# Raw fp32 weights as the stationary operand for experts with more than 128 tokens

## The chip, the cores and the metric

The kernel runs on one core of a Trainium2 chip. The time is that of the device, in microseconds (us), for one execution. A core has TensorE (PE, matrix products; its weight loads are listed apart as PEld), VectorE (DVE), ScalarE (ACT), GpSimd (POOL), SyncE (SP, which here issues every transfer), and 16 DMA engines. SBUF is the on-chip memory with 128 partitions, PSUM the accumulators that TensorE writes: eight banks of 512 fp32 columns.

## The reference

A trunk of two layers over 256 tokens of 1024 features, in fp32. Layer 0 has differential and stick-breaking attention and a dense SwiGLU; layer 1 has a convolution module, a chunked attention and then the part that the change is about, eight experts of which each token uses two:

```
logits = t @ w_router                      # t: 256 x 1024, after an RMSNorm
top_vals, top_idx = top_k(logits, 2); gates = softmax(top_vals)
for e in range(8):
    out += combine[:, e] * ((silu(t @ w_gate[e]) * (t @ w_up[e])) @ w_down[e])
```

w_gate[e] and w_up[e] are 1024 x 3584, w_down[e] is 3584 x 1024. The eight experts have 352 MB of weights in all, each used once. How many tokens an expert gets depends on the data; the two counts of a token add up to 512 over the experts.

## The kernel before

**Split products.** TensorE takes an operand in a rounded type, fp32r, at one pass a column, and true fp32 at more. The kernel keeps fp32 accuracy by splitting a number into a high part (fp32r) and a low part (the rest): a*b is a_hi*b_hi + a_lo*b_hi + a_hi*b_lo. Tokens and weights are both split. For weights ScalarE makes the high part (`hi`, L483: `whi` from `raw`) and VectorE the low part (`lo`, L781: `wlo`), for 128 x 2048 numbers at a time.

**Units.** SyncE loads weights in units of 1 MB into a ring `raw` of six slots (L369, L370); `whi` and `wlo` are rings of three. SyncE reuses a slot of `raw` once `lo_done` says that VectorE has done with it. ScalarE reuses a slot of `whi` once `pe_half` says that TensorE has finished the unit before. An expert is 42 units (`JOB`): seven chunks (`EC`) of 512 hidden columns, each with two units of gate and two of up weights, then 14 units of down weights. `gm(j, u)` numbers unit u of expert j through the whole kernel.

**One pass per expert.** Each engine has a hardware loop over experts 0 to 6 and the same body once more for expert 7 (`each_expert`, L460); the body is unrolled over the 42 units. For each expert TensorE gathers its tokens with matrices of zeros and ones (`pick`, `twin`; `gather`, L1595, eight groups during the down units of the expert before, evacuated by ScalarE in `gathered`, L694) into `g_hi`, `g_lo`, stationary tiles of 128 features x 128 tokens. A token tile is the stationary operand, and a weight tile with 512 columns the moving one. Results stand with tokens in the rows. ScalarE applies SiLU to the gate bank (L711, L721, L739), VectorE multiplies by the up bank (L1143, L1146), TensorE turns the product over to get hidden features into rows (`turn_chunk`, L1679), ScalarE and VectorE split it into `ea_hi`, `ea_lo`. After the down units the result is split into `y_hi`, `y_lo`, and TensorE adds it to the tokens' places with a turned pick matrix (`scatter`, L1720, after unit 1 of the next expert); VectorE scales and adds (`add_outputs`, L1197).

**Classes.** The number of tokens gives the class (`cls_i`): 0 up to 64, 1 up to 128, 2 up to 192, 3 above. In class 0 the 128 columns of a tile hold high parts of the tokens in one half and low parts in the other (made by `twin`), so two matmuls give all three products, with a fold that adds the halves (`fold_gate`, L1671, for the gate; folded tiles in `turn_chunk`, L1695). Class 1 has one tile with three products. Class 2 has a whole tile with three products and a second one, folded, with two; class 3 has two whole tiles. In `products` (L1613) a unit of class 0 is 8 matmuls (L1618, L1633), one of class 1 is 12 (L1621 besides), one of class 2 is 20 (L1624 and L1630 besides). The test of the class is a branch within each unit.

## Time and profile before

| | |
|---|---|
| median of 3 runs | 1682.19 us (1681.84 to 1851.0) |
| the profiled execution's own time | 1679.45 us |
| its span, first to last instruction | 1677.6 us |
| TensorE busy | 1579.3 us, 94% |
| VectorE, ScalarE busy | 1180.6 us (70%), 1030.1 us (61%) |
| expert part, from the first pass to the end | about 524 to 1677 us |

Each engine runs its own instruction list and waits on semaphores for others, so a busy share tells little about what sets the time of a given stretch. The first 524 us (both attentions, the dense SwiGLU, the convolution and the routing) are the same code in both kernels except for a few small VectorE instructions of the routing. The rest are the eight passes.

### The profile page before, as it was taken

Reading aid. Unit: us, or ns where it says so; the run is one execution under the profiler, and the core shown is the slowest. Engines: PE = TensorE matmul, PEld = TensorE weight load, DVE = VectorE, ACT = ScalarE, POOL = GpSimd, SP = SyncE. Lnnn points to the kernel's source line nnn. Section 1 sums busy time; section 2 is a strip of 40 time slices with the busy share of each in tenths; the row PEclk is TensorE's granted clock in tenths of the full one; section 3 lists DMA queues with packets and bytes.
Section 4 is the critical chain, followed back from the end, with each engine's and each line's share of the span. In section 5 each row is a group of like instructions: output and inputs, shape, how many; then the busy total and the mean of one; then the engine's idle time right before and its main releaser. Section 6 shows DMA issues by size and latency. Waiting matters only on the chain.

```text
span 1677.6 us, 21509 instructions
## 1 busy us (share of the span) xinstructions
PE 1579.3 (94%) x7183; PEld 1251.7 (75%) x7184; DVE 1180.6 (70%) x971; ACT 1030.1 (61%) x959; POOL 29.4 (2%) x35
## 2 busy tenths in 40 slices
PE   8988999999798999999999999999999999988986
PEld 6866888878476787887677888888888777666764
DVE  4634645457977998878995555455554699998897
ACT  5455534346546887777884444444454589888784
POOL 0000000003300000000000000000000000000000
PEclk9979999999798999999999999999999999999998
DMA  9511555527054999999997566665665699999995
GB/s 343 185 51 50 176 178 185 183 83 251 1 175 140 376 405 384 363 333 316 385 401 264 195 204 202 196 198 199 202 202 198 226 372 405 387 391 400 365 381 202
DMA packets 184409, 425.84 MB, mean 254 GB/s; under 512 B 8197, under 2 KB 11445, under 8 KB 184279
## 3 DMA queue, kind: packets, MB, share of 16 engines
q1 hardware_dynamic: 184278, 423.86, 70.9%
q8 instruction: 112, 1.84, 0.4%
q14 instruction: 19, 0.15, 0.0%
HBM read 422.77 MB, written 1.06 MB: 253 GB/s over the span
## 4 chain that ended last, share of the span: by engine, by line
PE 70%; ACT 8%; issue 7%; DMA 7%; DVE 7%; DVEq 1%; ACTq 1%; SPq 0%
PE ps L1618 12%; PE ps L1633 12%; PE ps L1621 7%; PE ps L1260 6%; PE ps L1262 6%; PE ps L1261 6%; ACT whi L483 5%; PE ps L1630 5%; PE ps L1624 5%; DMA raw<-in_od_exp_down_dram 4%; DVE wlo L781 3%; PE ps L1695 2%; PE ps L1677 1%; DMA raw<-in_od_exp_gate_dram 1%; PE ps L1302 1%
## 5 line engine op out<-in xcount | busy, mean ns | idle before, releaser
L781 DVE TENSOR_TENSOR wlo<-raw,whi 128x2048 fp32r<-128x2048 f32 x399 | 909.6, 2291 | 380.7 <-ACT whi L483 377.6
L483 ACT CAST whi<-raw 128x2048 fp32r<-128x2048 f32 x399 | 762.0, 1912 | 433.5 <-PE ps L1633 239.8
L1618 PE MATMUL ps<-whi,g_hi 128*128 128x512 f32 x896 | 275.2, 429 | 23.2 <-ACT e_a L739 17.3
L1633 PE MATMUL ps<-wlo,g_hi 128*128 128x512 f32 x896 | 246.2, 396 | 6.2 <-issue 4.9
L1618 PEld LDWEIGHTS ps<-whi,g_hi 128*128 128x128 f32 x896 | 164.1, 190 | 87.9 <-issue 32.4
L1633 PEld LDWEIGHTS ps<-wlo,g_hi 128*128 128x128 f32 x896 | 168.4, 188 | 48.3 <-issue 5.6
L1618 PE MATMUL ps<-whi,ea_hi 128*128 128x512 f32 x448 | 123.7, 397 | 4.5 <-ACT e_a L739 4.5
L1633 PE MATMUL ps<-wlo,ea_hi 128*128 128x512 f32 x448 | 124.4, 399 | 3.1 <-DVE wlo L781 2.7
L1633 PEld LDWEIGHTS ps<-wlo,ea_hi 128*128 128x128 f32 x448 | 82.7, 188 | 29.2 <-DVE wlo L781 10.5
L1618 PEld LDWEIGHTS ps<-whi,ea_hi 128*128 128x128 f32 x448 | 79.4, 189 | 20.8 <-ACT whi L483 5.1
L1621 PE MATMUL ps<-whi,g_lo 128*128 128x512 f32 x336 | 92.1, 395 | 0.0
L1621 PEld LDWEIGHTS ps<-whi,g_lo 128*128 128x128 f32 x336 | 63.1, 188 | 15.3
L1262 PE MATMUL ps<-whi,f_lo 128*128 128x512 f32 (+1 forms) x192 | 72.8, 379 | 0.0
L1260 PE MATMUL ps<-whi,f_hi 128*128 128x512 f32 (+1 forms) x192 | 72.3, 376 | 0.0
L1261 PE MATMUL ps<-wlo,f_hi 128*128 128x512 f32 (+1 forms) x192 | 72.1, 375 | 0.0
L1624 PE MATMUL ps<-whi,g_hi 128*128 128x512 f32 x224 | 61.3, 395 | 0.0
L1630 PE MATMUL ps<-wlo,g_hi 128*128 128x512 f32 x224 | 61.3, 395 | 0.0
L1677 PE MATMUL ps<-e_raw,kept 128*128 128x512 f32 x98 | 52.5, 618 | 7.5 <-DVE x L1201 6.0
L1695 PEld LDWEIGHTS ps<-kept,e_a 128*128 128x128 f32 x392 | 50.3, 191 | 3.2
L1695 PE MATMUL ps<-kept,e_a 128*128 128x128 f32 x392 | 51.7, 275 | 0.0
L1260 PE MATMUL ps<-whi,e_hi 128*128 128x512 f32 x128 | 50.8, 397 | 0.5 <-DVE wlo L781 0.5
L1261 PE MATMUL ps<-wlo,e_hi 128*128 128x512 f32 x128 | 51.0, 399 | 0.0
(303 smaller groups left out, 2055.2 us busy)
## 6 DMA issues: line engine op xcount, KB each, us to landing
raw<-in_od_exp_gate_dram SPq DMA_DIRECT2D x112, 1024.0 KB, 7.3
raw<-in_od_exp_up_dram SPq DMA_DIRECT2D x112, 1024.0 KB, 7.3
raw<-in_od_exp_down_dram SPq DMA_DIRECT2D x112, 1024.0 KB, 9.3
raw<-in_ev_w_in_dram SPq DMA_DIRECT2D x12, 1024.0 KB, 11.3
raw<-in_ev_ffn_gate_dram SPq DMA_DIRECT2D x11, 1024.0 KB, 5.1
raw<-in_ev_ffn_up_dram SPq DMA_DIRECT2D x11, 1024.0 KB, 5.2
raw<-in_ev_ffn_down_dram SPq DMA_DIRECT2D x11, 1024.0 KB, 4.9
raw<-in_od_w_in_dram SPq DMA_DIRECT2D x10, 1024.0 KB, 5.1
```

What stands on the lines that cost most here:

```text
L483: act.copy(whi[:, r, :], raw[:, s, :]).then_inc(hi_done, 1)
L781: dve.tensor_tensor(wlo[:, r, :], raw[:, s, :], whi[:, r, :].bitcast(F32), ALU.subtract).then_inc(lo_done, 1)
L1260: pe.matmul(dst, a_hi, b_hi, start=start, stop=False)
L1261: pe.matmul(dst, a_hi, b_lo, start=False, stop=False)
L1262: return pe.matmul(dst, a_lo, b_hi, start=False, stop=stop)
L1618: pe.matmul(dst, a_hi, b_hi, start=first, stop=False)
L1621: pe.matmul(dst, a_lo, b_hi, start=False, stop=False)
L1624: pe.matmul(dst, a_hi, b_hi, start=first, stop=False)
L1630: pe.matmul(dst, a_hi, b_lo, start=False, stop=final)
L1633: last = pe.matmul(dst, a_hi, b_lo, start=False, stop=final)
L1677: pe.matmul(ps[:, 6, :], kept[:, K_FOLD:K_FOLD + P], e_raw[:], start=True, stop=True).then_inc(S["e_tr"], 1)
L1695: last = pe.matmul(ps[:, (0 if c == EC - 1 else 4) + t, i * P:(i + 1) * P], e_a[:, t, i * P:(i + 1) * P], kept[:, K_FOLD:K_FOLD + P], star ...
```

## The change

Experts with more than 128 tokens take a path of their own, the wide pass. Its weights are not split: a 128 x 128 tile of `raw` is the stationary operand in true fp32, and the tokens move (`g_w`, `ea_w`: features in the rows, up to 256 token columns). Results stand with hidden features in the rows, so the product of SiLU(gate) and up is at once the moving operand of the down units; there is no fold, no turn and no split of it. 136 columns (`WIDE`) are always multiplied, and the other 120 only in class 3, which now means more than 136 tokens. At the end of the pass the down result is scaled by 0.5, turned by 16 transposes and split as before; the pick matrices carry values so that the scatter is unchanged in form. The low part of the tokens is made for all 256 columns of `twin` in one instruction.

In a wide pass ScalarE and VectorE skip the splitting and only count (`skipped`; TensorE itself advances `lo_done`, which frees the slots). The first three units of a pass are split ahead by the pass before only if the next class is under 2; for expert 0, whose first three units are split before the routing is known, the wide unit multiplies both parts (`first`). On TensorE `split_unit` does what `products` did for classes 0 (`folded`) and 1; each of the 42 units now tests the class and has the code of all three variants; ScalarE and VectorE test once per pass. The scatter has 8 matmuls, and 8 more if the expert before was wide.

```diff
+WIDE = P + 8
...
+                ea_w = sb("ea_w", [P, E_FF // P, SEQ], F32, tmp)
...
+            g_w = sb("g_w", [P, KD, SEQ], F32, moe)
...
+            y_w = ea_w[:, KD:2 * KD, :]
...
+            def gathered(i, r, cls):
+                k0 = 2 * (r % 4)
+                found = ps[:, 2 + r % 2, :].rearrange("p (k s) -> p k s", k=2)
+                if r < 4:
+                    with act.If(cls < 2):
+                        act.wait_ge(S["ga_mm"], GATHERS * i + (r + 1))
+                        act.copy(g_hi[:, k0:k0 + 2, :], found[:, :, 0:P]).then_inc(S["ga_ev"], 1)
+                    with act.Else():
+                        act.wait_ge(S["ga_mm"], GATHERS * i + (r + 1))
+                        act.copy(g_w[:, k0:k0 + 2, :], found).then_inc(S["ga_ev"], 1)
+                else:
+                    act.wait_ge(S["ga_mm"], GATHERS * i + (r + 1))
+                    act.copy(g_lo[:, k0:k0 + 2, :], found[:, :, 0:P]).then_inc(S["ga_ev"], 1)
...
+            def high_out(t):
+                for h in range(2):
+                    last = act.copy(y_hi[t][:, h * C:(h + 1) * C], ps[:, Y_BANK[t][h], :])
+                    if t == 0:
+                        last.then_inc(S["y_hi_s"], 1)
...
+                elif not last:
+                    with act.If(nxt < 2):
+                        hi_of(j, u + RING)
...
+            def wide_pass(j, nxt, last):
+                def skipped(n):
+                    act.wait_ge(hi_done, gm(j, JOB - n))
+                    act.nop().then_inc(hi_done, n)
+                if is_first(j):
+                    with act.If(j < 1):
+                        skipped(JOB - RING)
+                    with act.Else():
+                        skipped(JOB)
+                else:
+                    skipped(JOB)
+                for c in range(EC):
+                    act.wait_ge(pe_half, gm(j, 4 * c + 2))
+                    act.wait_ge(S["e_ufree"], EC * j + c)
+                    act.activation(e_a[:].rearrange("p t c -> p (t c)"), ps[:, 0:2, :].rearrange("p b c -> p (b c)"),
+                                   ACT.Silu).then_inc(S["e_silu"], 2)
+                    if c == 1:
+                        put_out(j)
+                if not last:
+                    for r in range(GATHERS):
+                        gathered(j + 1, r, nxt)
+                    for u in range(JOB, JOB + RING):
+                        with act.If(nxt < 2):
+                            hi_of(j, u)
+                act.wait_ge(pe_half, gm(j, JOB))
+                act.activation(y_w[:, 0:4, :].rearrange("p k s -> p (k s)"), ps[:, 4:6, :].rearrange("p b c -> p (b c)"),
+                               ACT.Copy, scale=0.5).then_inc(S["e_hi"], EC)
+                act.wait_ge(S["e_tr"], 2 * EC * j + EC)
+                high_out(1)
+                act.wait_ge(S["e_tr"], 2 * EC * j + 2 * EC)
+                high_out(0)
...
+                with act.If(cls < 2):
+                    for u in range(JOB):
+                        step(j, u, cls, nxt, last)
+                with act.Else():
+                    wide_pass(j, nxt, last)
...
+            for i, most in enumerate((H, P, WIDE)):
+                last = dve.tensor_scalar(over_f[:, i, :], ps[:, 4, 0:N_EXP], float(most), None, ALU.is_gt)
...
+            def low_out(j, t):
+                for h in range(2):
+                    hs = slice(h * C, (h + 1) * C)
+                    dve.wait_ge(S["y_hi_s"], 2 * j + (1 if t else h + 1))
+                    last = dve.tensor_tensor(y_lo[t][:, hs], ps[:, Y_BANK[t][h], :], y_hi[t][:, hs].bitcast(F32),
+                                             ALU.subtract)
+                if t == 0:
+                    last.then_inc(S["y_lo_s"], 1)
+            def wide_pass(j, nxt, last):
+                for c in range(EC):
+                    if c == 0:
+                        add_outputs(j)
+                    dve.wait_ge(pe_half, gm(j, 4 * c + 4))
+                    dve.wait_ge(S["e_silu"], 2 * EC * j + (2 * c + 2))
+                    dve.tensor_tensor(ea_w[:, 4 * c:4 * c + 4, :].rearrange("p k s -> p (k s)"),
+                                      ps[:, 2:4, :].rearrange("p b c -> p (b c)"),
+                                      e_a[:].rearrange("p t c -> p (t c)"), ALU.mult).then_inc(S["e_ufree"], 1)
+                    if c == 1 and not last:
+                        dve.wait_ge(S["pt_mm"], j + 1)
+                        make_pick(j + 1)
+                dve.wait_ge(pe_half, gm(j, JOB))
+                dve.tensor_scalar(y_w[:, 4:8, :].rearrange("p k s -> p (k s)"), ps[:, 6:8, :].rearrange("p b c -> p (b c)"),
+                                  0.5, None, ALU.mult).then_inc(S["e_lo"], EC)
+                if not last:
+                    with dve.If(nxt < 2):
+                        dve.wait_ge(lo_done, gm(j, JOB))
+                        lo_of(j, JOB)
+                low_out(j, 1)
+                low_out(j, 0)
+                if not last:
+                    for u in range(JOB + 1, JOB + RING):
+                        with dve.If(nxt < 2):
+                            lo_of(j, u)
...
+                    pe.wait_ge(S["e_lo"], EC * j + (EC - 1 if v == 0 else v // 2 + 1))
+                pe.wait_ge(hi_done, g + 1)
+                for dst, a_hi, _, b_hi, _, first, _ in unit_cells(u):
+                    pe.matmul(dst, a_hi, b_hi, start=first, stop=False)
+                if not folded:
+                    for dst, _, a_lo, b_hi, _, _, _ in unit_cells(u):
+                        pe.matmul(dst, a_lo, b_hi, start=False, stop=False)
+                pe.wait_ge(lo_done, g + 1)
+                for dst, a_hi, _, _, b_lo, _, final in unit_cells(u):
+                    last = pe.matmul(dst, a_hi, b_lo, start=False, stop=final)
+                last.then_inc(pe_half, 1)
...
+            def wide_unit(j, u, cls, first):
+                s, r = (G_MOE + u) % RAW, (G_MOE + u) % RING
+                kn = 4 if u < 4 * EC else 2
+                parts = [whi[:, r, :].bitcast(F32), wlo[:, r, :].bitcast(F32)] if first and u < RING else [raw[:, s, :]]
+                blocks = 4 if u < 4 * EC else KD
+                bank = 2 * (u // 2 % 2) if u < 4 * EC else 4
+                opens = u % 2 == 0 if u < 4 * EC else u == 4 * EC
+                def tokens(k, cs):
+                    return g_w[:, u % 2 * 4 + k, cs] if u < 4 * EC else ea_w[:, 2 * (u - 4 * EC) + k, cs]
+                def cells(cs):
+                    for i, part in enumerate(parts):
+                        for k in range(kn):
+                            for b in range(blocks):
+                                start = opens and i == 0 and k == 0 and b % 2 == 0 and cs.start == 0
+                                dst = ps[:, bank + b // 2, b % 2 * SEQ + cs.start:b % 2 * SEQ + cs.stop]
+                                yield dst, cols_view(part, kn)[:, k, b * P:(b + 1) * P], tokens(k, cs), start
+                def free_previous(ins):
+                    if u > (RING if first else 0):
+                        ins.then_inc(lo_done, 1)
+                c = u // 4
+                if u < 4 * EC:
+                    if u % 4 == 0 and c:
+                        pe.wait_ge(S["e_silu"], 2 * EC * j + 2 * c)
+                    if u % 4 == 2 and c:
+                        pe.wait_ge(S["e_ufree"], EC * j + c)
+                else:
+                    if u == 4 * EC:
+                        pe.wait_ge(S["e_silu"], 2 * EC * j + 2 * EC)
+                        pe.wait_ge(S["pt_ev"], j + 1)
+                    pe.wait_ge(S["e_ufree"], EC * j + ((u - 4 * EC) // 2 + 1 if u < GATHER_AT else EC))
+                if len(parts) == 1:
+                    pe.wait_ge(raw_in[s], slot_landed(j, u))
+                else:
+                    pe.wait_ge(lo_done, gm(j, u + 1))
+                todo = list(cells(slice(0, WIDE)))
+                for i, (dst, w_, a_, start) in enumerate(todo[:-1]):
+                    ins = pe.matmul(dst, w_, a_, start=start, stop=True, skip_group_check=True)
+                    if i == 0:
+                        free_previous(ins)
+                with pe.If(cls > 2):
+                    for dst, w_, a_, start in cells(slice(WIDE, SEQ)):
+                        pe.matmul(dst, w_, a_, start=start, stop=True, skip_group_check=True)
+                dst, w_, a_, start = todo[-1]
+                pe.matmul(dst, w_, a_, start=start, stop=True, skip_group_check=True).then_inc(pe_half, 1)
+            def wide_out(j):
+                pe.wait_ge(S["e_hi"], EC * (j + 1))
+                pe.wait_ge(S["e_lo"], EC * (j + 1))
+                for t in (1, 0):
+                    for b in range(KD):
+                        last = pe.transpose(ps[:, Y_BANK[t][b // 4], b % 4 * P:(b % 4 + 1) * P],
+                                            y_w[:, b, t * P:(t + 1) * P], ident)
+                        if t == 1 and b == 0:
+                            last.then_inc(lo_done, 1)
+                    last.then_inc(S["e_tr"], EC)
...
+            def wide_step(j, u, cls):
+                if is_first(j) and u <= RING:
+                    with pe.If(j < 1):
+                        wide_unit(j, u, cls, True)
                     with pe.Else():
-                        whole_tile(0).then_inc(S["e_tr"], 2)
-                with pe.Else():
-                    folded_tile(0).then_inc(S["e_tr"], 1)
+                        wide_unit(j, u, cls, False)
+                else:
+                    wide_unit(j, u, cls, False)
+                if u == JOB - 1:
+                    wide_out(j)
...
+            def scatter(j, was):
                 pe.wait_ge(S["y_lo_s"], j + 1)
                 for bank, t, h in SCATTER:
-                    hs = slice(h * C, (h + 1) * C)
-                    for n in range(2):
-                        pe.matmul(ps[:, bank, :], put_r[:, n, t, :], y_hi[n][:, hs], start=n == 0, stop=False)
-                        last = pe.matmul(ps[:, bank, :], put_r[:, n, t, :], y_lo[n][:, hs], start=False, stop=n == 1)
-                    last.then_inc(S["sc_mm"], 1)
+                    pe.matmul(ps[:, bank, :], put_r[:, 0, t, :], y_hi[0][:, h * C:(h + 1) * C], start=True, stop=False)
+                with pe.If(was > 1):
+                    for y in (y_hi[1], y_lo[1]):
+                        for bank, t, h in SCATTER:
+                            pe.matmul(ps[:, bank, :], put_r[:, 1, t, :], y[:, h * C:(h + 1) * C], start=False, stop=False)
+                for bank, t, h in SCATTER:
+                    pe.matmul(ps[:, bank, :], put_r[:, 0, t, :], y_lo[0][:, h * C:(h + 1) * C],
+                              start=False, stop=True).then_inc(S["sc_mm"], 1)
...
+                cls, was = class_of(pe, j), class_of(pe, j - 1)
                 for u in range(JOB):
-                    unit(j, u, cls)
+                    if u == 0:
+                        pe.wait_ge(S["ga_ev"], GATHERS * j + GATHERS)
+                    with pe.If(cls < 1):
+                        split_step(j, u, True)
+                    with pe.Else():
+                        with pe.If(cls < 2):
+                            split_step(j, u, False)
+                        with pe.Else():
+                            wide_step(j, u, cls)
                     if u == LEAD - 1:
-                        scatter(j)
-                    if u < 4 * EC and u % 4 == 2:
-                        fold_gate(j, u // 4, whole)
-                    if u % 4 == 1 and 4 < u <= 4 * EC + 1:
-                        turn_chunk(j, u // 4 - 1, cls)
+                        scatter(j, was)
                     if u == 7:
+                        pe.wait_ge(S["sc_add"], 4 * j + 4)
...
-            scatter(N_EXP)
+            scatter(N_EXP, class_of(pe, N_EXP - 1))
```

## Rows read from the trace of the kernel before

**Rows 1.** The page, section 1: busy us (share of the span) xinstructions, by engine.
```profile
PE 1579.3 (94%) x7183; PEld 1251.7 (75%) x7184; DVE 1180.6 (70%) x971; ACT 1030.1 (61%) x959; POOL 29.4 (2%) x35
```

**Rows 2.** Table by stretch, passes 0, 1, 3, 4, 6 and 7, headed by its columns.
```profile
core 0: us, PE busy (x) PEld busy (x) DVE busy (x) ACT busy (x) POOL busy (x), PEclk, DMA share, GB/s
524.00:637.00 113.00, 107.46 (x497) 84.40 (x498) 103.74 (x68) 95.88 (x77) 0.00 (x0) 1.00 0.95 354
637.00:767.00 130.00, 129.96 (x600) 105.99 (x599) 107.95 (x68) 91.91 (x69) 0.00 (x0) 1.00 0.99 355
...
884.00:1106.00 222.00, 222.00 (x1013) 179.32 (x1013) 117.88 (x85) 104.87 (x92) 0.00 (x0) 1.00 0.62 208
1106.00:1323.00 217.00, 217.00 (x993) 175.26 (x992) 114.42 (x82) 100.82 (x89) 0.00 (x0) 1.00 0.62 202
...
1436.00:1552.00 116.00, 103.67 (x475) 80.42 (x476) 108.11 (x70) 96.37 (x77) 0.00 (x0) 0.99 1.04 393
1552.00:1677.00 125.00, 104.43 (x439) 77.52 (x437) 105.93 (x71) 86.41 (x65) 0.00 (x0) 0.95 0.85 317
```

**Rows 3.** Waits, 884 to 1323 us: who for whom, total us, times, longest.
```profile
DVE wlo L781 <- ACT whi L483: 183.8, 82, 4.7
ACT whi L483 <- PE ps L1633: 175.4, 66, 5.5
PEld ps L1618 <- issue: 6.7, 28, 0.2
```

**Rows 4.** The page, section 6: transfers issued, KB each, us to landing.
```profile
raw<-in_od_exp_gate_dram SPq DMA_DIRECT2D x112, 1024.0 KB, 7.3
```

**Rows 5.** Instructions in order of time, PE, pass 3: start us, us, engine, line.
```profile
1009.66 1.09 PE L1618 MATMUL ps<-whi,g_hi 128*128 128x512 f32 x4
...
1014.33 0.60 PE L1689 MATMUL ps<-kept,e_a 128*128 128x128 f32 x4
1014.77 1.06 PE L1695 MATMUL ps<-kept,e_a 128*128 128x128 f32 x8
...
1016.60 1.09 PE L1621 MATMUL ps<-whi,g_lo 128*128 128x512 f32 x4
...
1020.32 1.02 PE L1677 MATMUL ps<-e_raw,kept 128*128 128x512 f32 x2
...
1022.12 1.09 PE L1621 MATMUL ps<-whi,g_lo 128*128 128x512 f32 x4
```

**Rows 6.** Instructions in order of time, PE, the first of six gathers.
```profile
1062.67 0.28 PE L1607 MATMUL ps<-pick,h_hi 128*128 128x256 f32 x1
...
1063.61 1.09 PE L1618 MATMUL ps<-whi,ea_hi 128*128 128x512 f32 x4
```

**Rows 7.** Scatter line L1726, passes 3 and 4: ns min/median/max, first and last start.
```profile
L1726 PE MATMUL ps<-ea_hi,put_r x8: 389/390/397, 885.9 to 889.1; 128*128 128x512 f32 x8
...
L1726 PE MATMUL ps<-ea_hi,put_r x8: 387/389/398, 1107.5 to 1110.7; 128*128 128x512 f32 x8
```

**Rows 8.** Instructions in order of time, weight loads, pass 5.
```profile
1381.07 1.09 PEld L1695 LDWEIGHTS ps<-kept,e_a 128*128 128x128 f32 x8
```

**Rows 9.** Groups by line and shape, from 600 us: busy us, mean ns.
```profile
L781 DVE TENSOR_TENSOR wlo<-raw,whi 128x2048 fp32r<-128x2048 f32 x306 | 697.1, 2290 | 238.5 <-ACT whi L483 238.0
...
L1157 DVE TENSOR_TENSOR ea_lo<-ps,ea_hi 128x512 fp32r<-128x512 f32 x16 | 10.3, 683 | 1.9 <-ACT ea_hi L729 1.9
...
L711 ACT ACTIVATE e_a<-ps 128x512 f32<-128x512 f32 x14 | 8.4, 599 | 53.0 <-PE ps L1695 48.1 <-PE ps L1633 4.9
...
L1237 DVE CUSTOM_DVE_ANT_0 fin_x<-x 128x1024 f32<-128x1024 f32 x2 | 2.4, 1224 | 0.2 <-DVEq L1234 0.2
```

**Rows 10.** The page, section 3: instruction queue, packets, MB, share of 16 engines.
```profile
q8 instruction: 112, 1.84, 0.4%
```

**Rows 11.** The same queue, 1436 to 1552 us.
```profile
q8 instruction: 12, 0.20, 0.7%
```

**Rows 12.** Waits, 632 to 638 us, at the loop's back edge.
```profile
PE ps L1618 <- issue: 1.3, 1, 1.3
```

**Rows 13.** Instructions in order of time, expert 7's start, after the loop.
```profile
1551.04 1.01 PE L1633 MATMUL ps<-wlo,g_hi 128*128 128x512 f32 x2 [3.85 <-issue]
```

293 lines of the change are left out of this document (106 added, 187 removed).

## The prediction

> **What bounds the kernel now.** I read the page first: TensorE (PE) is busy 94% of a span of 1677.6 us [rows 1]. Such a share is a mean over stages, so I cut the expert part into its eight passes, one per expert [rows 2]. Two kinds stand out. Passes 3 and 4 last 222 and 217 us in these cuts; TensorE is busy all of it while the transfers use 0.62 of the DMA engines. Passes 0, 2, 5, 6 and 7 last 113 to 125 us in such cuts (three of them shown), TensorE has gaps, and the transfers use 0.85 to 1.04. Pass 1 (130 us) has TensorE busy for 129.96 us and DMA at 0.99: both are full. The reference, evaluated on its own inputs, routes 34, 75, 27, 129, 130, 43, 61 and 13 tokens to the eight experts, so the long passes are the two experts with more than 128 tokens (class 2 in the kernel), pass 1 is the one class 1 expert, and the rest are class 0.
>
> In passes 3 and 4 ScalarE waits 175.4 us for TensorE and VectorE 183.8 us for ScalarE's high parts [rows 3]: the two splitting engines follow TensorE. There TensorE's instruction stream alone sets the time. A unit (1 MB of weights [rows 4]) takes 4.67 us, 20 matmuls of 512 columns at 233.4 ns [rows 5]. Adding up one pass: 42 units x 4.67 = 196.0; seven folds, 2 records each, at 433 ns = 6.1; seven turns of 0.44 + 0.90 = 9.4; 16 scatter matmuls x 0.233 = 3.7; 48 gather matmuls at 0.94 us per eight = 5.6 [rows 6]; the turned picks 0.9. That is 221.7 us, and from scatter to scatter the trace has 885.9 to 1107.5, or 221.6 [rows 7]. The sum closes, so it can be changed term by term.
>
> **The price of the new matmul.** The wide path multiplies true fp32: stationary 128x128 of raw weights, moving 136 token columns, two records per matmul, each with its own weight load. Two relatives are in the trace. The fold of a chunk (L1695, eight fp32 records with 128 moving columns, new stationary each matmul) starts at 1014.77, and the four matmuls after it must have begun 0.93 us before 1016.60; so 0.90/8 = 112 ns a record. The gate fold (L1677, 512 columns) by the same subtraction takes 0.87/2 = 433 ns [rows 5]. The line between them is 0.84 ns a column, which puts 136 columns at 118.8 ns. A unit has 16 matmuls, 32 records: 3.80 us, and 42 units 159.7 us against 196.0. Bounds: not below 112 ns (150.5 us a pass); above, the same fold in a transfer-bound pass issued eight weight loads in 1.09 us, (1.09 - 0.19)/7 = 128 ns each [rows 8], or 172 us a pass. I take 118.8, as the dense row is the like case.
>
> The rows have eight different weight loads inside 0.90 us, so loads hide behind matmuls. The Trainium skill ("TensorE: Matmul & The Clock Gate", Measured speedup vs the span model) says that a weight load overlaps a running matmul only where their row groups differ. By that rule a full-height load would stand in the open; with the skill's figure for a load of 128 columns, 107 ns, a record would by estimate cost 226 ns and the two passes 288 us more, a sum near 1890. The row speaks against it.
>
> **What else changes in a wide pass.** The folds and turns go (-6.1, -9.4). At its end come 16 transposes at 0.11 = 1.8 us, and ahead of them TensorE has to wait until ScalarE and VectorE have scaled the last banks: 0.27 us for the last matmul to drain (four transposes span 0.60 us, less three pitches of 0.11 [rows 5]) and a 1024-column VectorE pass of 1.22 to 1.28 us [rows 9], 1.6 us in the open. Within the pass SiLU (two of 0.6 us in one) and the product (1.3 us) [rows 9] each have two units, 7.6 us, before their banks are needed; they are hidden. Scatter after a class 0 expert falls from 16 matmuls to 8, after a wide one it stays 16. Pass 3: 159.7 + 1.9 + 5.6 + 0.9 + 1.8 + 1.6 = 171.5; pass 4: 173.4. Against 221.7 each: -50.2 and -48.3, together **-98.5**. Transfers need 42 x 1.05 MB at the 393 GB/s of pass 6 [rows 2], 112 us, so they do not become the bound.
>
> **Class 1.** TensorE-bound; it loses 8 scatter matmuls: **-1.9**. **Class 0.** The same eight matmuls a unit, half the scatter, shorter copies of the gathered tokens; all of it beside transfers at 393 GB/s: **0**. If that cover went, half a scatter would be 1.9 us a pass.
>
> **From wide to narrow (4 to 5).** In a wide pass nothing is split; the next pass's three first high parts are made beforehand, but VectorE has to do, after TensorE's end, its scaling (1.2), one low part (2.3), four low halves of the result (2.7) and only then the low part of unit 1 (2.3) [rows 9]. Unit 1 then has its data some 9 us after the end where it used to need it after 4. The slots of the ring stay full meanwhile and so transfers stand still. Between 0 and +6, I take **+3**.
>
> **Code.** TensorE tests the class in each unit and so runs past the code of all three variants. Before, a unit had 40 matmul and weight-load instructions; now 16 + 24 + 128 = 168, and in the loop's first three units another 256 (128 in the fourth) for the case of j = 0. With gathers, turns, picks and scatter a pass grows from some 2,240 to some 8,300. Instructions come by a queue of their own in packets of 16.4 KB, 112 in all [rows 10] and 12 in a pass [rows 11]; three passes that I cut, of classes 0, 1 and 2, have 12 each, so skipped code is fetched too. 12 x 16.4 KB over 2,240 instructions is 88 B each, waits and branches included; 8,300 at that rate are 44 packets, and since waits and branches grow less than matmuls I take 37, 73 B each. Extra traffic: 25 x 16.4 KB = 0.4 MB, 1.1 us in each of six transfer-bound passes, +7. Then the jumps: the loop's back edge costs TensorE 1.3 us [rows 12], and leaving the loop 3.85 us [rows 13], the price of a fetch not made ahead under full transfers. Inside units before, where 16 matmuls were jumped, waits were 0.2 us at most [rows 3]. After the back edge the first units now hold some 31 KB each (424 instructions); I charge 1.5 us more in each of seven passes, +10. Together **+17**; the ends are 0 and the second rival's +148.
>
> **Sum.** The profiled execution took 1679.45 us, its span 1677.6. 1679.5 - 98.5 - 1.9 + 3 + 17 = 1599.6. The median of the runs, 1682.19, lies 2.7 above it: **1602**. Its own range: 1578 (115 ns a record, -10, and code at 3 in place of 17) to 1628 (128 ns, +25).
>
> **Rivals.**
> *First: the loop's heads miss.* In units 0 to 2 each jump is longer than one piece of 16.4 KB. If each waits for a fetch of 3.9 us in seven loop passes, that is 82 us, less the 10 already charged: 1674. For it: the 3.85 us [rows 13]. Against it: the ring of six slots can cover a few us in a narrow pass. The Trainium skill ("Runtime: NRT & Kernel Launch", Instruction fetch mechanics) states that a taken branch whose target isn't in the current two-page window forces a fetch before execution goes on; its 16 KiB blocks agree with the queue's 0.20 MB in 12 packets.
> *Second: code transport becomes the bound, and the kernel is slower.* With some 37 pieces a pass, a narrow pass of 113 us leaves 3.05 us a piece. If each needs 3.9 us, one after another, a narrow pass takes 144: +29 in four class 0 passes, +15 in pass 1, +17 in the last, 148 in all, less the 17 charged: 1733. The like comes out if all pieces use one DMA engine, where a packet takes 1.05 us (0.7% of 16 engines' 116 us over 12): 25 more cost 26 us in each transfer-bound pass. It decides once a piece costs over 3.05 us, and eats the whole gain at 3.5. Wide passes (173 us, 4.7 us a piece) would not show it. For it: passes sit at the transfer limit. Against: 3.85 us is one lone fetch, its packet is 1.05 us, and fetches ahead of the engine overlap.
> *Third: it doesn't do what it says.* Were a count above 136, the other 120 columns would be multiplied too, some 105 ns x 1344 records = 141 us a pass, 1884. The counts 129 and 130 exclude it unless the chip routes otherwise. Were the loads not hidden, a record would take some 2 x 112 ns, 283 us more in all, 1885. The two together are the far end.
>
> **Chances.** Forecast 0.68; first rival 0.14; second 0.12; far end 0.03; better than 1578 0.03. A measurement tells 2% from no change: 1648.5 and 1715.8. Faster: 0.68 + 0.03 + 0.06 of the first rival's lower part = 0.77. Slower: 0.10 of the second and the far end = 0.13. Same: 0.10. The range 1578 to 1668 leaves out 0.03 below and most of the second rival and half of the first above.
>
> **What would show it.** Right: 672 matmuls of two records on the new line in passes 3 and 4, units of 3.8 us, the passes 171 to 174 us from scatter to scatter, DMA share near 0.8 in them, and narrow passes within 3 us of before. Wrong: a unit of over 4.1 us (the record's price), TensorE waits named "issue" of 3 us and more at the loop's head (first rival) or in every other unit of narrow passes, which then last 130 us or more, with three times as many instruction packets (second); units of 7 us with two groups of columns (third). TensorE idle for 6 us or more in unit 1 of pass 5 would be the handover mis-sized.

## The result and the profile after

The changed kernel is **slower**. Its median is 1851.43 us (4 runs, 1839.36 to 1856.09) beside 1683.2 us for the kernel before in the same rounds: a ratio of 1.099, 95% interval 1.092 to 1.106. The forecast was 1602. One of the four runs of the kernel before took 1851.0 us in a slower state of the chip; every ratio here is of fast runs alone. The profiled execution took 1839.36 us, its span is 1837.6, some 12 us under the median.

The profile page of the changed kernel, its section 1 (busy us, share of the span, instructions by engine), the instruction queue from its section 3 (packets, MB, share of 16 engines) and the shares of the chain of waits from section 4:

```profile
PE 1538.6 (84%) x7971; PEld 1257.4 (68%) x7972; DVE 981.3 (53%) x827; ACT 845.8 (46%) x821; POOL 29.1 (2%) x35
...
q8 instruction: 299, 4.90, 1.1%
...
PE 75%; issue 12%; ACT 8%; DVE 3%; DVEq 0%; DMA 0%; ACTq 0%; SPq 0%
```

TensorE went from 94% of the span to 84%, though its busy time fell by only 41 us [rows 1]. No other engine took over: VectorE and ScalarE both did less. The new thing in the chain is "issue", 12% of it, time in which TensorE waited for nothing that the profile shows. And the instruction queue carries 299 packets for 112 [rows 10]. The same table by stretch as [rows 2], for passes 0, 1, 3, 4, 5, 6 and 7 of the changed kernel (cut by eye, so that some overlap):

```profile
core 0: us, PE busy (x) PEld busy (x) DVE busy (x) ACT busy (x) POOL busy (x), PEclk, DMA share, GB/s
532.00:693.00 161.00, 120.02 (x478) 89.96 (x476) 106.65 (x66) 93.18 (x76) 0.00 (x0) 0.86 0.78 277
678.00:840.00 162.00, 139.70 (x596) 110.05 (x596) 106.33 (x64) 88.70 (x69) 0.00 (x0) 0.93 0.76 267
...
998.00:1184.00 186.00, 170.36 (x1424) 167.80 (x1424) 15.45 (x19) 17.05 (x26) 0.00 (x0) 0.97 0.70 239
1184.00:1367.00 183.00, 172.99 (x1432) 170.45 (x1432) 18.15 (x22) 20.75 (x26) 0.00 (x0) 0.98 0.71 243
...
1381.00:1539.00 158.00, 114.69 (x480) 85.72 (x481) 105.30 (x67) 94.97 (x76) 0.00 (x0) 0.93 0.78 278
1523.00:1680.00 157.00, 114.73 (x470) 84.97 (x470) 106.05 (x66) 93.31 (x76) 0.00 (x0) 0.91 0.78 278
1680.00:1824.00 144.00, 109.83 (x423) 81.45 (x424) 100.48 (x61) 87.42 (x66) 0.00 (x0) 0.92 0.73 265
```

The wide passes (two middle rows) did get shorter. The narrow ones, which the forecast left alone, grew from some 113 us to 158, and in them **no** resource is full: TensorE busy 115 of 158 us, DMA share 0.78 where it was 0.95 to 1.04 [rows 2], VectorE 105 of 158. When all shares fall together, something outside the table sets the time. From the scatter of one pass to that of the next (first starts of the scatter line, as in [rows 7]), with the instruction packets that landed in each such stretch:

```
stretch            0      1      2      3      4      5      6      7
class              0      1      0      2      2      0      0      0
before, us     110.6  129.3  118.2  221.6  216.5  113.2  117.4  107.3
  packets         11     13     12     12     11     12     13     10
after, us      161.6  160.0  164.1  181.8  181.7  157.8  149.2  135.9
  packets         36     36     36     36     36     36     33     29
difference     +51.0  +30.7  +45.9  -39.8  -34.8  +44.6  +31.8  +28.6
```

The differences sum to +158.0 (of the rest of the span's +160, some +4 lies ahead of the first scatter and -2 behind the last stretch): the two wide passes gave 74.6 back, the six others took 232.6. Waits in stretch 5 of the changed kernel, 1381 to 1539 us (who for whom, total us, times, longest), and then the instruction queue in the same stretch:

```profile
ACT whi L489 <- PE ps L1711: 49.5, 25, 10.4
DVE wlo L829 <- ACT whi L489: 48.8, 28, 9.7
...
PEld ps L1705 <- issue: 30.9, 19, 9.6
...
PE ps L1705 <- issue: 22.9, 11, 9.2
...
PE ps L1834 <- issue: 7.1, 2, 4.6
```

```profile
q8 instruction: 36, 0.59, 1.6%
```

The splitting engines wait for TensorE and TensorE waits for nothing named. In the same stretch of the kernel before, TensorE's weight loads at the like line (L1618) waited 5.5 us in all on "issue", the longest 1.6. TensorE's own instructions in order of time (start us, length us, line, idle time before and its releaser), four lines of pass 5 in the changed kernel:

```profile
1440.99 1.19 PE L1705 MATMUL ps<-whi,g_hi 128*128 128x512 f32 x4 [2.19 <-issue]
...
1454.58 1.20 PE L1705 MATMUL ps<-whi,g_hi 128*128 128x512 f32 x4 [0.80 <-issue]
...
1460.17 1.19 PE L1705 MATMUL ps<-whi,g_hi 128*128 128x512 f32 x4 [1.60 <-issue]
...
1465.54 1.19 PE L1705 MATMUL ps<-whi,g_hi 128*128 128x512 f32 x4 [2.35 <-issue]
```

The waits stand at the first matmul of a unit (L1705), right behind the place where the code of the other classes is jumped.

### The profile page after: what moved, and what is told of

The parts are those of the page before. It is cut to its first block, busy times and chain, and to the rows that moved or that the text cites. A ratio compares the mean times of both kernels' runs of the same rounds, so it can differ in the third digit from the quotient of the medians.

```text
span 1837.6 us, 22577 instructions
## 1 busy us (share of the span) xinstructions
PE 1538.6 (84%) x7971; PEld 1257.4 (68%) x7972; DVE 981.3 (53%) x827; ACT 845.8 (46%) x821; POOL 29.1 (2%) x35
## 4 chain that ended last, share of the span: by engine, by line
PE 75%; issue 12%; ACT 8%; DVE 3%; DVEq 0%; DMA 0%; ACTq 0%; SPq 0%
PE ps L1758 16%; PE ps L1705 14%; PE ps L1711 13%; ACT whi L489 6%; PE ps L1316 6%; PE ps L1318 6%; PE ps L1317 6%; PE ps L1708 2%; PE ps L1796 1%; DVE cv L1062 1%; PE ps L1358 1%; PE ps L1765 1%; PE ps L1784 1%; DVE wlo L829 1%; PE ps L1663 1%
## 5 line engine op out<-in xcount | busy, mean ns | idle before, releaser
L829 DVE TENSOR_TENSOR wlo<-raw,whi 128x2048 fp32r<-128x2048 f32 x315 | 719.6, 2294 | 409.7 <-ACT whi L489 403.8
L489 ACT CAST whi<-raw 128x2048 fp32r<-128x2048 f32 x315 | 599.7, 1908 | 465.1 <-PE ps L1711 279.9
L1705 PE MATMUL ps<-whi,g_hi 128*128 128x512 f32 x672 | 222.6, 456 | 136.7 <-issue 88.2
L1705 PEld LDWEIGHTS ps<-whi,g_hi 128*128 128x128 f32 x672 | 132.1, 209 | 199.3 <-issue 116.3
L1758 PE MATMUL ps<-g_w,raw 128*128 128x136 f32 x1680 | 210.2, 284 | 20.3 <-issue 20.1
L1758 PEld LDWEIGHTS ps<-g_w,raw 128*128 128x128 f32 x1680 | 203.4, 194 | 23.8 <-issue 23.7
L1711 PE MATMUL ps<-wlo,g_hi 128*128 128x512 f32 x672 | 202.6, 426 | 7.8 <-issue 6.1
L1705 PE MATMUL ps<-whi,ea_hi 128*128 128x512 f32 x336 | 99.1, 418 | 33.7 <-issue 19.7
L1758 PE MATMUL ps<-ea_w,raw 128*128 128x136 f32 x840 | 102.1, 279 | 0.0
L1758 PEld LDWEIGHTS ps<-ea_w,raw 128*128 128x128 f32 x840 | 99.4, 190 | 0.2
L1705 PEld LDWEIGHTS ps<-whi,ea_hi 128*128 128x128 f32 x336 | 61.6, 198 | 51.9 <-issue 27.7
L1318 PE MATMUL ps<-whi,e_lo 128*128 128x512 f32 x128 | 50.4, 394 | 0.0
```

The source lines that it names most:

```text
L489: act.copy(whi[:, r, :], raw[:, s, :]).then_inc(hi_done, 1)
L829: dve.tensor_tensor(wlo[:, r, :], raw[:, s, :], whi[:, r, :].bitcast(F32), ALU.subtract).then_inc(lo_done, 1)
L1318: return pe.matmul(dst, a_lo, b_hi, start=False, stop=stop)
L1705: pe.matmul(dst, a_hi, b_hi, start=first, stop=False)
L1711: last = pe.matmul(dst, a_hi, b_lo, start=False, stop=final)
L1758: ins = pe.matmul(dst, w_, a_, start=start, stop=True, skip_group_check=True)
```

## The experiments

**Theory A:** TensorE draws the code that it jumps as well as the code that it runs; tripling it makes the fetches the bound of narrow passes. **Theory B:** something else in the new narrow passes costs the time (the changed split code, the handover, the jump itself as an instruction). Eleven kernels tell them and finer versions apart. In one table first, then each; us from scatter to scatter, packets behind the stroke:

```
                             us    0       1       2       3       4       5       6       7
t1_test_per_pass        1616.1  118/5   135/8   123/8   189/31  171/24  110/4   113/1   114/5
t2_no_tail              1652.6  131/24  134/22  130/24  172/23  172/22  129/23  125/23  110/18
t3_before_padded        1910.2  163/33  154/33  159/34  222/33  219/32  160/33  157/34  139/30
t4_before_pad_in_one    1723.3  118/13  136/14  124/15  228/14  223/14  118/13  123/15  107/10
t5_light_transfers      1665.6  109/12  129/12  117/12  222/12  217/12  110/12  112/12  105/12
t6_light_padded         1798.3  134/34  136/32  140/34  222/33  218/32  142/34  140/32  123/31
t7_pad_in_seven         1922.6  150/25  154/27  156/26  235/26  232/25  150/26  152/27  140/22
t8_class3_apart         1623.1  119/5   137/8   121/7   190/20  177/14  108/4   113/1   113/4
t9_no_first_variant     1798.0  159/32  151/32  158/32  172/32  176/32  157/33  151/31  135/29
t10_narrow_merged       1630.8  125/9   135/9   128/11  182/29  172/24  123/10  117/8   108/7
t11_padded_no_transfers 1691.0  117/34  130/32  121/34  222/33  217/33  118/33  115/33  107/30
```

### The class tested once a pass

On TensorE the test moves out of the unit: three whole bodies of 42 units, each with its scatter, picks and gathers. Every matmul and every wait is that of the changed kernel; only what lies between them in the code differs.

```diff
-                for u in range(JOB):
-                    with pe.If(cls < 1):
-                        split_step(j, u, True)
-                    ...
+                with pe.If(cls < 1):
+                    whole(lambda u: split_step(j, u, True))
+                with pe.Else():
+                    with pe.If(cls < 2):
+                        whole(lambda u: split_step(j, u, False))
+                    with pe.Else():
+                        whole(lambda u: wide_step(j, u, cls))
```

> The changed kernel with TensorE's class test made once per pass: three whole bodies (class 0, class 1, wide), each with its own scatter, picks and gathers; every instruction that is executed is the same. The body of a pass grows a little in bytes, but only one of the three is run through, with one long jump. Theory A (code transport: TensorE draws every piece of code that it runs past, about 35 packets of 16.4 KB a pass, some 4.4 us each in narrow passes, 154 us over 35 packets): a narrow pass draws under 10 packets and is back at 113 to 120 us, wide passes stay near 172 to 180; 1590 to 1625 us. Theory B (the new narrow work itself, its waits and the order of the scatter, costs the time): narrow passes stay at 150 us or more, 1830 to 1860 us. Theory C (only the first units of a pass miss their code): 1640 to 1800 us, since the long jumps miss too.

Measured: 1616.05 us, ratio to the kernel before 0.960 (0.957 to 0.964). With the same arithmetic as the changed kernel it is 235 us shorter and **4% faster than the kernel before**; of the eleven it is the best. Its page, and its table by stretch for passes 5 and 6:

```profile
PE 1475.2 (91%) x7971; PEld 1232.3 (76%) x7972; DVE 973.5 (60%) x827; ACT 843.4 (52%) x821; POOL 29.5 (2%) x35
...
q8 instruction: 103, 1.69, 0.4%
```

```profile
1266.00:1375.00 109.00, 103.78 (x477) 81.56 (x475) 103.43 (x66) 91.12 (x74) 0.00 (x0) 0.98 1.02 383
...
1375.00:1488.00 113.00, 104.61 (x472) 81.39 (x472) 105.67 (x68) 93.97 (x78) 0.00 (x0) 0.97 1.04 389
```

Passes 5 and 6 stand at the transfer limit again (1.02 and 1.04) and are 3.5 and 4.8 us shorter than before. Theory B in the form "the new split path is slower" falls. The counts, 4 packets in stretch 5 and 1 in stretch 6, say that a pass that repeats the class 0 body hardly fetches at all.

### The skipped second group of columns left out

In each wide unit the changed kernel also holds 16 matmuls for tokens beyond 136, which no expert of this input has.

```diff
-                with pe.If(cls > 2):
-                    for dst, w_, a_, start in cells(slice(WIDE, SEQ)):
-                        pe.matmul(dst, w_, a_, start=start, stop=True, ...)
```

> The changed kernel without the matmuls for token columns 136 to 255, which no expert of this input needs; they are never executed, so only skipped code goes: 64 of 168 instructions in each unit. TensorE's program shrinks from 1.39 to 1.00 MB, so a pass from about 35 to about 24 packets. Theory A: narrow passes fall from 154 to 24 x 4.4 = 106, that is to the transfers' 113 to 125 us; wide passes lose up to 10; 1610 to 1690 us. Theory B: no change, 1840 to 1860. Theory C (first units): their skipped code halves, so 1800 to 1845.

Measured: 1652.62 us, 0.981 (0.977 to 0.985): 199 us of the 235 come back by deleting code that never runs. Packets in a pass fall from 36 to 23, narrow passes to 125 to 134 us. In stretch 5 the 13 packets that went are worth 28.7 us, 2.2 each; the next 19, which the first experiment takes away, 19.4 us, 1.0 each. In a narrow pass the deleted test is itself never reached, so that only code went. Against the kernel before, the gain is 1.9%, with an interval that reaches across 2%. Stretch 5 of this kernel:

```profile
1271.00:1400.00 129.00, 111.01 (x479) 84.02 (x478) 107.85 (x68) 95.03 (x78) 0.00 (x0) 0.95 0.98 361
```

Here the length is neither the packets' nor the transfers': 23 packets at 4.4 us would be 101 us and the transfer limit is some 110 to 113, yet the pass takes 129, with 12.8 us of "issue" waits on TensorE and the DMA engines at 0.98. The time lost to code and the time bound by transfers add up; the longer of the two doesn't hide the other.

### The kernel before with skipped code added

The converse: nothing of the change, but 32 matmuls behind a test that never holds, in every unit.

```diff
+            def skipped_code(cls, n):
+                with pe.If(cls > 2):
+                    for _ in range(n):
+                        pe.matmul(ps[:, 0, 0:P], kept[:, 0:P], kept[:, 0:P], ...)
...
+                    skipped_code(cls, 32)
```

> The kernel before, with code added that is never executed: in each of the 42 units 32 fp32 matmuls under the test for class 3, which no expert of this input has. TensorE's program is 1.40 MB as in the changed kernel (1.39), nothing that is executed changes but one more test a unit. Theory A: narrow passes go from 113 to 150 us or more, wide passes (222 us for about 35 packets, 6.3 us each) stay; 1683 + 5 x 40 + 20 = 1900, between 1830 and 1950 us. Theory B: 1683 to 1700. Theory C: the pad is alike in all units, so the first units alone give at most 1683 + 7 x 8 = 1740.

Measured: 1910.15 us, 1.135 (1.131 to 1.139), +229 us. By stretch, pass 3 and a cut that holds pass 5 (1450 to 1610 us), and the instruction queue in the latter:

```profile
1009.00:1231.00 222.00, 222.00 (x1014) 179.33 (x1013) 117.89 (x85) 104.84 (x92) 0.00 (x0) 1.00 0.60 198
...
1450.00:1610.00 160.00, 118.95 (x479) 85.99 (x480) 108.92 (x69) 98.89 (x79) 0.00 (x0) 0.91 0.81 285
```

```profile
q8 instruction: 33, 0.54, 1.3%
```

This is the picture of the changed kernel, in a kernel whose arithmetic is the old one: 160 us, 33 packets, 0.81 of the transfers, TensorE 119 us busy. **Theory A is shown.** It also shows where code costs: pass 3, 222 us and 33 packets (6.7 us each), shows no loss at all; pass 5, with room for one each 3.4 us, comes out at 4.8 us each.

### The same amount of skipped code in one piece

```diff
+                skipped_code(cls, 32 * JOB)
                 for u in range(JOB):
```

> The kernel before with the same amount of code that is never executed (42 x 32 fp32 matmuls, 1.39 MB of program), but in one block at the head of a pass, jumped over at once. Theory A as transport of what is run past, with a jump that leaves the prefetched stretch costing one fetch: at most 4 us a pass, 1683 to 1720 us. If instead every byte of the body is fetched whatever the jumps (a plain stream): as the padded kernel, 1830 to 1950.

Measured: 1723.3 us, 1.024 (1.021 to 1.027); 128 packets in all for 112. One long jump leaves nearly all its code unfetched. It costs some 5 to 7.5 us in each stretch but the last, in the wide ones too (228.4 and 223.0 us for 221.6 and 216.5). Stretch 7 shows nothing because the jump stands at the head of a pass, and pass 7's head lies in stretch 6; the first pass's lies ahead of the table (first scatter at 536.3 us for 527.8). So both kinds of jump have a price: a short one draws what it passes, a long one waits for its target.

### Fewer, longer jumps

```diff
+                    if u % 6 == 0:
+                        skipped_code(cls, 192)
```

> The kernel before with the same skipped code in seven blocks a pass (192 fp32 matmuls, 49 KB, ahead of every sixth unit). Each jump passes three packets' worth. If code that is jumped over by more than what is fetched ahead is left out, a jump costs one fetch (about 4 us): seven a pass, passes of 125 to 140 us in place of 113, about 13 to 20 packets a pass, 1683 + 8 x 20 = 1780 to 1860 us. If skipped code is drawn anyway: as the pad in each unit, 1900 to 1925.

Measured: 1922.58 us, 1.145 (1.142 to 1.148). Packets fall from 33 to 26 a pass, yet the time is that of the 33, or a little more, and wide passes lose 14 to 15.5 us, where the short jumps cost them 0 and 3 (235.3 and 232.0 us here). Seven jumps a pass, each over some 49 KB (three packets), save about one packet each, and TensorE has single waits of 4.0 to 5.8 us in stretch 5. In stretch 3 its "issue" waits sum to 7.4 of the 14 us; what the rest is stays open. Fewer packets were no gain here. The run also rules out the added test as the cause: 7 tests a pass cost as much as 42.

### Half the transfers, with and without the pad

Three kernels take the weights' transfers away in part: half of each transfer from the seventh expert unit on (without and with the pad of 32), and nearly none with the pad.

```diff
+                dst, src = dst[:, 0:k // 2, :], src[:, 0:k // 2, :]
```

> The kernel before with half of each expert unit transferred (0.5 MB in place of 1 MB, packets of the same size; the other half of the slot is what was there, so the output is not the reference's); a control for the next run. Narrow passes stay bound by VectorE (its busy time was 104 to 109 us a pass): 106 to 112 us each from scatter to scatter; wide ones as before, 222 and 217.

> The padded kernel before (32 skipped fp32 matmuls in each unit) with half of each expert unit transferred; the output is not the reference's. It tells what makes a packet of code cost 4.4 to 4.8 us in a narrow pass. Theory A1 (code shares the DMA engines with the weights and waits behind them): with the transfers at half load, narrow passes come down from 158 us to 107 to 125. Theory A2 (a fetch has its own latency and only one is under way): they stay at 145 to 160 whatever the weights do.

> The padded kernel before with nearly no weight transfers in the expert part (512 B a partition and unit in place of 8 KB, packets of 512 B; the output is not the reference's). With half the transfers a narrow pass of 34 packets took 134 to 142 us, 4.1 us a packet, with all of them 157 to 163, 4.7 us. If a fetch has a latency of its own of some 3.5 us or more: 34 packets x 3.5 to 4 = 119 to 136 us a narrow pass. If it is contention after all: VectorE's 106 to 112.

Measured: 1665.64, 1798.29 and 1691.03 us (one run each). Stretch 5 in each, in this order:

```profile
1321.00:1431.00 110.00, 102.79 (x478) 81.13 (x479) 105.83 (x70) 96.77 (x79) 0.00 (x0) 1.00 0.64 197
```

```profile
1378.00:1520.00 142.00, 113.90 (x478) 83.92 (x479) 107.92 (x70) 98.86 (x79) 0.00 (x0) 0.95 0.55 163
```

```profile
1334.00:1452.00 118.00, 108.03 (x480) 82.46 (x479) 108.52 (x70) 98.53 (x80) 0.00 (x0) 0.97 0.11 28
```

With the pad held at 33 to 34 packets, the pass takes 160 us (full transfers), 142 (half) and 118 (nearly none); that is 4.8, 4.2 and at most 3.6 us a packet. The last is an upper bound, as VectorE alone is busy for 108.5 us there and the pass without a pad took 110 at half the transfers. Over all padded narrow passes at half the transfers a packet stands for 3.9 to 4.4 us, which is neither of the two outcomes expected but lies between them. So **part of a fetch's price is waiting among weight packets, and part is its own**: at half the transfers, with the DMA engines at 0.55, the pad still costs 32 us. The Trainium skill ("DMA: Bandwidth & Descriptors", Queues, rings and completion order) states that a DMA engine arbitrates round-robin between queues at packet granularity. The fall of the price with the load agrees with a wait behind weight packets; these runs don't show the arbitration itself.

### Class 3 apart, heads without a second variant, the narrow classes in one body

Three finer questions. First, on top of the once-a-pass test, the second group of columns gets a fourth body, so that the wide body of this input has no skipped code:

```diff
-                        whole(lambda u: wide_step(j, u, cls))
+                        with pe.If(cls < 3):
+                            whole(lambda u: wide_step(j, u, False))
+                        with pe.Else():
+                            whole(lambda u: wide_step(j, u, True))
```

> The changed kernel with one test per pass, and the wide pass in two bodies, one without the columns past 136 (class 2) and one with them (class 3). Theory A: the wide passes, 188.8 and 170.5 us with the test per pass and 31 and 24 packets, draw some 18 packets and come to 172 to 178 each; 1590 to 1608 us against 1616. If the loss at the head of pass 3 comes from the jump alone it stays: 1612 to 1620.

Measured: 1623.07 us, 0.965 (0.963 to 0.967), no faster than the first and above both ranges expected, with 81 packets for 103. What the wide passes lose there is the way in and back. TensorE's instructions in order of time, first in this kernel at the heads of passes 3, 4 and 5, then in the once-a-pass kernel at the heads of passes 3 and 4:

```profile
896.52 5.44 PE L1758 MATMUL ps<-g_w,raw 128*128 128x136 f32 x30 [8.38 <-issue]
...
1085.12 6.69 PE L1758 MATMUL ps<-g_w,raw 128*128 128x136 f32 x30 [19.12 <-issue]
...
1266.54 2.07 PE L1705 MATMUL ps<-whi,g_hi 128*128 128x512 f32 x4 [6.87 <-issue]
```

```profile
895.67 6.18 PE L1758 MATMUL ps<-g_w,raw 128*128 128x136 f32 x30 [8.14 <-issue]
...
919.27 3.64 PE L1758 MATMUL ps<-g_w,raw 128*128 128x136 f32 x30
922.97 3.64 PE L1758 MATMUL ps<-g_w,raw 128*128 128x136 f32 x30
...
1084.20 5.79 PE L1758 MATMUL ps<-g_w,raw 128*128 128x136 f32 x30 [13.92 <-issue]
```

In the once-a-pass kernel, 8 us of entry at pass 3, and 13.9 at pass 4: from the wide body's end back to the loop's head and over two bodies to its own start. With the fourth body behind it, pass 4's entry costs 19.1 us and pass 5's 6.9. The 13.9 us are why stretch 3 takes 189 us there, and 182 in the changed kernel whose wide heads lie near.

Second, in the changed kernel, the heads of wide passes keep only one variant, which takes some 4 packets out of a pass:

```diff
-                if is_first(j) and u <= RING:
-                    with pe.If(j < 1):
-                        wide_unit(j, u, cls, True)
-                    ...
+                wide_unit(j, u, cls, False)
```

> The changed kernel without the variant of units 0 to 3 for a wide expert 0 (no code is executed less, since expert 0 of this input is class 0). This is the prediction's first rival by itself: code past the length of a packet at the loop's head. TensorE's program shrinks from 1.39 to 1.33 MB, 3 to 4 packets a pass. If the heads were the cause: 1674 to 1720 us. If code counts alike wherever it stands (4.4 us a packet in narrow loop passes): 1851 - 5 x 3.5 x 4.4 = 1775, and some 8 us off each wide pass, 1760 to 1790.

Measured: 1798.01 us, 1.070 (1.065 to 1.075): 53 us back, the narrow passes in the loop still 151 to 159 us. The heads are not the seat of the narrow passes' loss. In the wide passes they are its larger part: 171.7 and 175.9 us here for 181.8 and 181.7, the first as short as without the skipped columns, though it draws 32 packets for their 23.

Third, three bodies into two: classes 0 and 1 share one, with their small differences tested inside.

```diff
-                with pe.If(cls < 1):
-                    whole(lambda u: split_step(j, u, True))
+                with pe.If(cls < 2):
+                    whole(lambda u: split_step(j, u, cls))
```

> The changed kernel with two bodies a pass: classes 0 and 1 share one (the test for class 1's extra matmuls within each unit, as in the kernel before), the wide pass has the other; one test per pass between them. Against three bodies (1616 us) it saves the long jump where class 0 and class 1 follow each other (passes 0 to 2, which took 6 to 7 us more there than before), and gives up that a body of class 0 alone drew only 1 to 5 packets. If the jumps count: 1596 to 1612 us. If the packets count: 1616 to 1630.

Measured: 1630.82 us, 0.970 (0.968 to 0.972). Slower than three bodies, where I had hoped for a shorter jump: a pass of the merged body draws 8 to 10 packets in stretches 5 and 6, where the class 0 body alone drew 4 and 1, and takes 123 and 117 us for 110 and 113.

## Why the prediction was wrong

By its own steps:

- **The bound, and the price of the record: right.** In the once-a-pass kernel, the two rows shown above start 3.70 us apart, a unit of 32 records at 115.6 ns. I had 3.80 and 118.8. The weight loads are hidden: "PEld" is busy 167.80 of 186 us beside TensorE's 170.36. The rule of the Trainium skill that I weighed ("TensorE: Matmul & The Clock Gate", The mechanism) would by estimate have made it 226 ns; the trace does not agree with it for these records.
- **The end of a wide pass: nearly right.** TensorE's rows of the changed kernel around the end of pass 3:

```profile
1171.56 3.64 PE L1758 MATMUL ps<-ea_w,raw 128*128 128x136 f32 x30
1175.27 3.64 PE L1758 MATMUL ps<-ea_w,raw 128*128 128x136 f32 x30
1178.74 0.40 PE L1765 MATMUL ps<-ea_w,raw 128*128 128x136 f32 x2
...
1180.63 2.03 PE L1773 MATMUL ps<-kept,ea_w 128*128 128x128 f32 x16 [1.49 <-DVE ea_w L1236]
...
1188.66 6.81 PE L1758 MATMUL ps<-g_w,raw 128*128 128x136 f32 x30 [6.01 <-issue]
```

  The wait is 1.49 us (1.6 forecast), the transposes 2.03 (1.8). At the end of pass 4 in the once-a-pass kernel the wait was 2.91 us, behind ScalarE. The last row is the next pass's head, a wait for code.
- **The wide passes, 171.5 and 173.4 us: right but for the code in them.** Where the skipped group of columns is left out, they take 171.8 and 172.0. In the changed kernel they take 181.8 and 181.7, and my second rival had said that wide passes "would not show it". The -98.5 became -74.6. Some 5 us of the difference are the cuts: stretch 4 holds two units of pass 5 and measured 216.5 us before, where the sum took 221.7 for a whole wide pass.
- **Class 1 and class 0 by arithmetic, and the handover: small either way.** 0 to +6 us was given for the handover, +3 taken. TensorE in pass 5 of the once-a-pass kernel, at the low part of unit 1:

```profile
1264.42 1.21 PE L1711 MATMUL ps<-wlo,g_hi 128*128 128x512 f32 x4 [1.80 <-DVE wlo L829]
```

  Class 1's -1.9 was never seen by itself: its pass is 135.2 us there for 129.3, with 6.0 us of "issue" in it.
- **"Code", +17: the step that failed.** Its count held: 36 packets in most passes for 37 forecast, with skipped code drawn like any other. Its price did not. I charged each extra packet for the room that it takes in the transfers (1.1 us a pass) and 1.5 us at the head. What the packets cost is the time that TensorE stands waiting for them, and the slower work after it (below). The changed kernel against the once-a-pass one, the same matmuls in the same order, measures **235 us** by the medians and 221 by the two profiled executions. By stretch these 221 are 43.8, 24.8, 41.3, -7.0, 11.2, 48.1, 36.6 and 22.1: all but 4 of it in the narrow ones. The sum itself has a slip that changes nothing: its terms add up to 1599.1, not 1599.6.

The second rival named that mechanism, its place (narrow passes, every other unit, three times the packets, 130 us and more), and had 0.12. Its price was too low: it set 3.9 us a packet, 144 us a pass and 1733 us in all. Under full transfers it is 158 / 36 = 4.4 us, in the padded kernel before 159.8 / 33 = 4.8, and 3.9 to 4.4 in padded narrow passes with half the load. At the 4.4 us measured, its own rule (narrow length = packets x price) gives 37 x 4.4 = 163 us, about what stretches 0 and 2 show. The rule does not hold in between, as the 129 us of a pass with 23 packets show, and it put wide passes beyond its reach, which lost up to 10 us at their heads. The waits in stretch 5 are also fewer and shorter than it said: 11 at L1705, 2.1 us each in the mean. I had put its chance low with two reasons that the rows didn't carry. One was that the packet "is 1.05 us": that comes from the queue's busy share, and isn't what the engine waits for. The other was that fetches ahead of the engine overlap: no row of before showed two of them overlapping, while [rows 13] held a wait of 3.85 us under load. The product was within reach: 12 packets x 3.85 = 46 us stay under a pass of 113, 37 x 3.85 = 142 don't. It should have had far more weight than 0.12.

The first rival, misses at the loop's heads, was right on the places where the largest single waits stand: 9.69 us at the head of pass 1, 9.18 at pass 6's, 9.03 at pass 3's and 6.01 at pass 4's. Three of them, in order of time:

```profile
683.62 2.07 PE L1705 MATMUL ps<-whi,g_hi 128*128 128x512 f32 x4 [9.69 <-issue]
...
1006.71 3.08 PE L1758 MATMUL ps<-g_w,raw 128*128 128x136 f32 x12 [9.03 <-issue]
...
1528.71 2.07 PE L1705 MATMUL ps<-whi,g_hi 128*128 128x512 f32 x4 [9.18 <-issue]
```

It was wrong on the sum: the kernel without the heads' second variants got back 53 of 235 us with some 4 packets a pass less, 13 us for each such packet over the whole kernel (by the medians; the two profiled executions differ by 38 us, not 53). The skipped columns, which lie in every unit, got back 199 us with 13 less, 15 us each: about the same price. In the range that I gave, 1578 to 1668, lie the once-a-pass kernel and the one without the skipped columns: the arithmetic of the change was worth nearly what it was forecast to be (1616 us reached for 1602), and its layout on TensorE cost over three times the 67 us that this gains.

What stays open: the once-a-pass kernel's stretches 0, 2 and 7 are 7.2, 4.6 and 6.5 us longer than those of before. In 0 and 2 there are "issue" waits of that size, 7.6 and 8.5 us. In 7 no matmul has one; there TensorE waits 4.2 us at the first gate fold for VectorE's add of the outputs, which the kernel before does not show in its stretch 7:

```profile
1495.99 2.05 PE L1784 MATMUL ps<-e_raw,kept 128*128 128x512 f32 x2 [4.20 <-DVE x L1254]
```

No run took that apart.

## What to carry to other kernels

Count the bytes of code between two runs of an inner unit, run or jumped, as a transfer with its own latency: packets a pass times the longest fetch wait that the trace shows, against the length of the pass. A product near the length or above it is an alarm; one below it is no clearance, as 23 x 3.85 = 89 us stood against a pass of 113 that then took 129. A test of a mode that holds for a whole pass belongs outside the unit loop, even if the code is laid down three times; keep the body that repeats small enough to stay resident, and expect 5 to 19 us at each entry to a distant one, as measured here. A faster form of a rare case has to be charged in the common case's time, too.

## What the runs showed of the hardware

- **A small body stays resident.** The class 0 body of the once-a-pass kernel draws 1 packet of 16.4 KB in all of stretch 6 (113 us, 42 units), and that one at 1486.5 us, where pass 7 begins, whose body is a copy of its own behind the loop; from 1360 to 1486 us the queue carries none. Pass 7's copy then draws 5. The merged body of classes 0 and 1 draws 10 and 8 in stretches 5 and 6, and so did not stay. The instruction queue in the stretch 1375 to 1488 us:

```profile
q8 instruction: 1, 0.02, 0.1%
```

- **A fetch has a latency of its own.** With nearly no other transfers (28 GB/s), 33 packets in a pass of 118 us still leave 4.7 us of "issue" waits; with half of them, the pad costs 32 us a pass, though the DMA engines are at 0.55. The Trainium skill ("Runtime: NRT & Kernel Launch", Instruction fetch mechanics) states that the cost of crossing a 16 KiB boundary is mostly hidden. That agrees with passes of 11 to 13 packets in the kernel before, where a matmul's wait at the loop's back edge is 1.3 us [rows 12]; with 36 packets in 158 us the trace does not agree.
- **TensorE's granted clock fell where it waited for code.** In narrow passes it was 0.95 to 1.00 [rows 2] and is 0.86 to 0.93 in the changed kernel, so a larger part of each such stretch ran at 1.2 GHz in place of 2.4; 0.91 in the padded kernel before, which shares nothing with the change but the skipped code and its waits; 1.00 in the one with half the transfers and no pad. The scatter line in pass 3, in the middle of dense wide units, and in pass 5, among such waits, of the changed kernel (ns min/median/max, first and last start):

```profile
L1834 PE MATMUL ps<-ea_hi,put_r x4: 393/395/482, 1017.4 to 1018.1; 128*128 128x512 f32 x4
...
L1834 PE MATMUL ps<-ea_hi,put_r x4: 628/628/795, 1380.9 to 1382.4; 128*128 128x512 f32 x4
```

  628 ns against 395 for the same matmul. Busy time in pass 0 is 120.02 us, where a pass of the same class takes 104.61 in the once-a-pass kernel (pass 6): some of the wait for code comes again as slower work. In stretch 5 the busy time is 114.69 us for 103.78, 11 of the 48.1 us between the two kernels.
